# Keys and values of a head pair from three products of high and low parts

## The chip, the cores and the metric

The kernel runs on one core of a Trainium2 chip. TensorE (PE) multiplies, VectorE (DVE) and ScalarE (ACT) do the elementwise work and empty PSUM, GpSimd (POOL) adds a little, and SyncE (SP) issues the DMAs. The metric is the device time of one execution in microseconds; lower is better. Three executions of the kernel before took 2589.12, 2593.80 and 2593.94 us, so the median is 2593.8 us.

## The reference

One inference step of a two-layer decoder: a prompt of 1024 tokens and eight samples of eight new tokens each. Layer 0 mixes tokens by latent attention, layer 1 by causal pooling; a gated convolutional feed-forward layer follows each. The change lies in the prompt part of the attention, of which this is the core:

```python
cq = rms_norm(h @ w_dq, q_norm)
q = (cq @ w_uq).reshape(B, T, N_HEADS, QK_NOPE + QK_ROPE)
kv = h @ w_dkv
ckv = rms_norm(kv[..., :KV_LORA], kv_norm)
...
s = (einsum('bqhk,bsk->bhqs', qb, ckv) + einsum('bqhr,bsr->bhqs', qrb, kr)) * ATTN_SCALE
s = where(key_pos <= qpos, s, -inf)
p = softmax(s)
o = einsum('bhqs,bsk->bqhk', p, ckv)      # then w_uv and w_o
```

The kernel does not attend in the latent space for the prompt. For each head it multiplies the latents `ckv` (256 wide, 1024 tokens) by `w_uk` to get 64-wide keys and by `w_uv` to get 64-wide values.

## The kernel before

The kernel is one program of stages: the condition projection, the projections of the attention (`mla_project_stage`), the attention of the prompt (`mla_prompt_stage`, the stage that the change touches), that of the samples, and a long tail (output projection, feed-forward layers, pooling) which takes about 70% of the span. Every stage ends with a barrier of all engines. On each engine the instructions stand in the order in which the code writes them, and semaphores join the engines.

In the prompt stage the 16 heads are taken as 8 pairs. A pair has 16 steps, one for each block of 128 queries and each of its two heads; step n looks at n//2+1 blocks of keys. The steps are pipelined by hand. At step n PE writes the scores of step n+2 (L1025), then runs one job for the next pair, then on even steps multiplies the probabilities of steps n-2 and n-1 with the values (`values`, L1056), then transposes the probabilities of step n (`turn`, L1041). DVE adds the mask, takes the maximum (L899, L902), normalises (L909, L911) and copies the second half of long transposed rows (`second_half`, L920). ACT takes the exponentials (L829) and copies the first half of the transposed rows (L836). Steps 10 to 14 also carry a piece of a later condition projection (`late_w`, L1070, L1081, `take_late` L941).

The ten jobs of a pair stand at its predecessor's steps 0 to 9, in the order k0, k1, v0, q, q, v1, q, q, q, q. A k job makes keys for 512 tokens (128 x 512, both heads), a v job makes values for 512 tokens in four blocks of 128 tokens (128 x 128 each), and a q job makes queries (384 or 320 columns). ACT empties the bank of a k or v job (L818, L820), DVE that of a q job (L892). All jobs of a pair but the first use one PSUM bank, so the next job waits until that bank is emptied. The jobs of pair 0 have no predecessor: they run by themselves at the head of the stage, in two banks by turns.

The weights of a pair are one row of 1536 columns: 1024 for q, 256 for k and 256 for v. Before the change only the 1024 columns for q are split: ACT rounds them to float32r (`wq_hi`, L807; L858 for pair 0), DVE subtracts (`wq_lo`, L880), and a q job takes three products, high x high, high x low and low x high (L994, L995, L996). The k and v jobs multiply plain float32 weights and latents, at L1001 and L1009. `wq_hi` and `wq_lo` exist once, so the split of pair i+2 waits until all jobs of pair i+1 are done; it stands at step 15 of pair i on both engines, and at step 0 of pair 0 for pair 1. The first instruction of ACT in the stage waits for the tables `rot` and `mask` (L801).

In a row of the trace every product in float32 stands as two weight loads and two matmuls, and every product in float32r as one of each; both are printed as f32.

Of the kernel before, what the change touches and what calls it, by code (L numbers as in the profile page):

```python
# [16 lines left out]
F32R = mybir.dt.float32r  # L17
I32 = mybir.dt.int32
ALU = mybir.AluOpType
# [3 lines left out]
P = 128  # L23
# [629 lines left out]
def mla_prompt_stage(k, m):  # L653
# [2 lines left out]
    STEPS = 2 * QB  # L656
    with ExitStack() as own:
        raw = [m.first_pair, k.sbuf(own, "pair_raw1", [P, PAIR_W])[:]]
        wq_hi = k.sbuf(own, "wq_hi", [P, 2 * QT * P], F32R)
        wq_lo = k.sbuf(own, "wq_lo", [P, 2 * QT * P], F32R)  # L660
        rot = k.sbuf(own, "rot", [P, 2, NT])
        mask = k.sbuf(own, "mask", [P, P])
        by_parity = lambda name, shape: [k.sbuf(own, f"{name}{s}", shape) for s in range(2)]
# [43 lines left out]
        @block.sync  # L707
        def _(sp):
            def load(i):
                if i >= 2:  # L710
                    sp.wait_ge(job_done, 10 * (i - 1))
                sp.dma_start(raw[i % 2], io["pair_w"][i]).then_inc(raw_in[i % 2], 16)

            def load_late(u):
                if u >= 2:
                    sp.wait_ge(late_done, u - 1)
                sp.dma_start(late_w[u % 2][:], io["ada_late"][u]).then_inc(late_in[u % 2], 16)

            sp.dma_start(rot[:], io["rot"]).then_inc(const_in, 16)
            sp.dma_start(mask[:], io["mask"]).then_inc(const_in, 16)  # L720
            load(1)
            sp.dma_start(m.table[:], io["page_table"]).then_inc(table_in, 16)
            for u in range(2):
                load_late(u)
            sp.dma_start(io["kr_out"], m.kr[0:ROPE, :]).then_inc(latent_out, 16)
            sp.dma_start(io["ckv_out"], m.ckv[:]).then_inc(latent_out, 16)
            for i in range(HP):
                if i + 2 < HP:
                    load(i + 2)
                for h in range(LATE_A_PAIR):  # L730
                    u = LATE_A_PAIR * i + h + 2
                    if u < LATE_UNITS:
                        load_late(u)
                if i == HP - 2:
                    sp.wait_ge(table_in, 16)
                    sp.wait_ge(job_done, 10 * HP)
                    for b in range(2):
                        m.load_cache(sp, io, b, m.cache[b], ahead_in)
                    sp.dma_start(m.wuv[:], io["wuv"]).then_inc(ahead_in, 16)
            sp.wait_ge(ahead_in, 16 * (2 * PAGES + 1))  # L740
            sp.dma_start(m.wuk[:], io["wuk"]).then_inc(wuk_in, 16)
            sp.wait_ge(wuk_in, 16)
            sp.wait_ge(latent_out, 32)
# [56 lines left out]
        def _(act):  # L800
            act.wait_ge(const_in, 32)  # L801

            def split(i, s, n):

                act.wait_ge(raw_in[s], n - 16 * (1 - s))
                act.wait_ge(job_done, 10 * i)
                act.activation(wq_hi[:], raw[s][:, 0:2 * QT * P], ACT.Copy).then_inc(wq_hi_ready, 1)  # L807

            def job(i, j, s):
                if not BY_ACT[j]:  # L810
# [44 lines left out]
                    if n in SLOT_OF_JOB and not last:  # L855
                        job(i + 1, SLOT_OF_JOB[n], 1 - s)

            act.activation(wq_hi[:], raw[0][:, 0:2 * QT * P], ACT.Copy).then_inc(wq_hi_ready, 1)  # L858
            for j in range(len(JOBS)):
                job(0, j, 0)  # L860
            exps(0, 0, 0)
# [8 lines left out]
        def _(dve):  # L870
# [1 line left out]
                dve.tensor_copy(keys[s][64:P, 0, :], m.kr[64:P, 0:SEQ])  # L872
                dve.tensor_copy(keys[s][0:64, 1, :], m.kr[0:64, 0:SEQ]).then_inc(keys_init, 1)  # L873

            place_rope(0)
            dve.wait_ge(const_in, 32)

            def split(i, s):
                dve.wait_ge(wq_hi_ready, i + 1)
                dve.tensor_tensor(wq_lo[:], raw[s][:, 0:2 * QT * P], wq_hi[:], ALU.subtract).then_inc(wq_lo_ready, 1)  # L880

            def job(i, j, s):
                if not BY_DVE[j]:
# [60 lines left out]
            def pair(i, s, jj, b, first=False, last=False):  # L944
                most, norm, take, lo = (each_step(i, first, last, *x) for x in
                                        ((1, maxes), (0, normalise), (-2, attended), (-1, second_half)))
                for n in range(STEPS):
# [9 lines left out]
                    if n in SLOT_OF_JOB and not last:  # L957
                        job(i + 1, SLOT_OF_JOB[n], 1 - s)

            split(0, 0)  # L960
            for j in range(len(JOBS)):
                job(0, j, 0)
            place_rope(1)
# [10 lines left out]
        def _(pe):  # L974
            def job(i, j, s):
# [2 lines left out]

                d, a = job_counts(i, max(j - 1, 0)) if isinstance(i, int) and i == 0 else job_counts(i, j)
                if j == 0:  # L980
                    wait(pe, wq_hi_ready, i + 1 if i else 0)
                    wait(pe, late_taken, GROUPS_A_PAIR * (i - 1))
                if j == FIRST_Q:
                    pe.wait_ge(wq_lo_ready, i + 1)
                wait(pe, job_a, a)
                wait(pe, job_d, d)
                kind = JOBS[j][0]
# [9 lines left out]
                elif kind == "k":  # L997
                    half = JOBS[j][1]
                    for t in range(LT):
                        o = 2 * QT * P + t * P  # L1000
                        last = pe.matmul(bank, raw[s][:, o:o + P], m.ckv[:, t, half * 512:(half + 1) * 512],  # L1001
                                         start=t == 0, stop=t == LT - 1)
                else:
                    half = JOBS[j][1]
                    for b in range(4):
                        key = (half * 4 + b) * P
                        for t in range(LT):
                            o = (2 * QT + LT) * P + t * P
                            last = pe.matmul(bank[:, b * P:(b + 1) * P], m.ckv[:, t, key:key + P],  # L1009
                                             raw[s][:, o:o + P], start=t == 0, stop=t == LT - 1)  # L1010
                last.then_inc(job_done, 1)

            def score(N, i, n, s):
# [294 lines left out]
class Latents:  # L1308


    def __init__(self, k, ctx):
# [2 lines left out]
        self.ckv = k.sbuf(ctx, "ckv", [P, LT, NT])  # L1314
        self.kr = k.sbuf(ctx, "kr", [P, NT])
        self.qs = k.sbuf(ctx, "qs", [P, HEADS, NS])
        self.wuk = k.sbuf(ctx, "wuk", [P, HP, KV_LORA])
        self.table = k.sbuf(ctx, "page_table", [1, DEC_B * PAGES], I32)
        self.base = k.nc.sbuf_base
        size = 4 * PAGES * CACHE_W  # L1320
# [1368 lines left out]
```

## Time and profile before

| what | value |
|---|---|
| median of three runs | 2593.8 us (2589.12 to 2593.94) |
| profiled execution: its own time | 2593.91 us |
| profiled execution: span | 2592.1 us |
| mean granted PE clock, of full speed | 0.985 |
| PE busy | 2455.8 us (95%) |
| PE weight loads busy | 2251.8 us (87%) |
| DVE, ACT, POOL busy | 1703.6 (66%), 1277.6 (49%), 315.5 us (12%) |
| prompt stage | about 148 to 660 us of the span |
| one pair of the prompt stage | 62.5 us |

A busy PE is not PE at its peak: matmuls are pipelined, so the recorded duration of one is longer than the distance to the next. What a matmul costs in a dense stretch is read from the distance between starts. A line of the timeline that merges x instructions gives the start of the first and the time to the end of the last; that time, less one duration, over x-1 is the distance.

### The profile page before, as it was taken

The numbers are of one execution on the slowest core, as the hardware profiler recorded it, in microseconds if no ns is written. First come the engines' busy times: TensorE is split into PE (matmuls) and PEld (weight loads), VectorE is DVE, ScalarE is ACT, GpSimd is POOL, SyncE is SP. The second block draws the span as 40 slices with busy tenths as digits, with TensorE's granted clock in tenths as the row PEclk, the third lists the DMA queues.
The fourth block names the chain that finished last, engine by engine and source line by source line (L and its number), as shares of the span: only waits on it lengthen the run. The fifth ranks groups of instructions, "written<-read, shape, count | busy, mean of one in ns | idle before, by whom it ended". The sixth has DMA issues, their size and how long they took to land.

```text
span 2592.1 us, 48326 instructions
## 1 busy us (share of the span) xinstructions
PE 2455.8 (95%) x18588; PEld 2251.8 (87%) x18588; DVE 1703.6 (66%) x3268; ACT 1277.6 (49%) x2909; POOL 315.5 (12%) x341
## 2 busy tenths in 40 slices
PE   5989999999889899999999999999999999999996
PEld 3966767665569889999999999999989999999996
DVE  5445555556324677766668867777785877866666
ACT  4544444434125665444465555555645555544444
POOL 0000000000002331000023113103222401200003
PEclk9999999999999999999999999999999999999998
DMA  6122222226434122222232222223222222232221
GB/s 242 37 95 94 94 94 94 94 82 214 170 128 175 58 82 82 86 86 90 88 100 83 82 67 89 82 82 119 87 70 81 90 82 90 82 125 91 90 90 66
DMA packets 71573, 255.07 MB, mean 98 GB/s; under 512 B 7827, under 2 KB 15379, under 8 KB 64435
## 3 DMA queue, kind: packets, MB, share of 16 engines
q1 hardware_dynamic: 70914, 251.83, 28.6%
q8 instruction: 151, 2.47, 0.4%
q14 instruction: 76, 0.61, 0.1%
q10 hardware_dynamic: 432, 0.15, 0.0%
HBM read 244.88 MB, written 7.07 MB: 97 GB/s over the span
## 4 chain that ended last, share of the span: by engine, by line
PE 52%; DVE 10%; ACT 3%; issue 3%; POOL 2%; DMA 0%; POOLq 0%; ACTq 0%; DVEq 0%
PE psum L2501 10%; PE psum L2500 10%; PE psum L2499 10%; PE psum L2474 5%; PE psum L2476 5%; PE psum L2475 5%; DVE t_conv L2331 3%; DVE t_w_lo L2313 2%; DVE t_y L2363 1%; PE psum L2452 1%; PE psum L2454 1%; PE psum L2027 1%; PE psum L2453 1%; POOL t_stat L1953 1%; DVE t_scaled L1794 1%
## 5 line engine op out<-in xcount | busy, mean ns | idle before, releaser
L2499 PE MATMUL psum<-t_h,t_w_hi 128*128 128x272 f32 x2816 | 817.0, 290 | 3.2 <-DVE t_w_lo L2313 3.2
L2501 PE MATMUL psum<-t_h,t_w_lo 128*128 128x272 f32 x2816 | 813.7, 289 | 0.0
L2500 PE MATMUL psum<-t_h,t_w_hi 128*128 128x272 f32 x2816 | 812.4, 288 | 0.0
L2499 PEld LDWEIGHTS psum<-t_h,t_w_hi 128*128 128x128 f32 x2816 | 532.0, 189 | 4.6 <-DVE t_w_lo L2313 3.4
L2500 PEld LDWEIGHTS psum<-t_h,t_w_hi 128*128 128x128 f32 x2816 | 532.3, 189 | 1.1
L2501 PEld LDWEIGHTS psum<-t_h,t_w_lo 128*128 128x128 f32 x2816 | 532.1, 189 | 0.0
L2331 DVE SCALAR_TENSOR_TENSOR t_conv<-t_u,t_taps,t_conv 128x272 f32<-128x272 f32 (+2 forms) x528 | 338.9, 642 | 152.4 <-ACT t_conv L2235 146.2
L2474 PE MATMUL psum<-t_g_hi,t_w_hi 128*128 128x272 f32 x1408 | 410.1, 291 | 25.3 <-DVE t_w_lo L2313 15.7
L2363 DVE TENSOR_TENSOR t_y<-psum,t_y 128x272 f32<-128x272 f32 x640 | 279.5, 437 | 201.8 <-PE psum L2476 197.2
L2475 PE MATMUL psum<-t_g_lo,t_w_hi 128*128 128x272 f32 x1408 | 405.3, 288 | 0.0
L2476 PE MATMUL psum<-t_g_hi,t_w_lo 128*128 128x272 f32 x1408 | 404.7, 287 | 0.0
L2313 DVE TENSOR_TENSOR t_w_lo<-t_raw,t_w_hi 128x1024 fp32r<-128x1024 f32 x280 | 343.5, 1227 | 79.9 <-ACT t_w_hi L2204 79.8
L2204 ACT ACTIVATE t_w_hi<-t_raw 128x1024 fp32r<-128x1024 f32 x280 | 298.9, 1068 | 83.8 <-PE psum L2476 77.3
L1953 POOL TENSOR_TENSOR t_stat<-t_stat,t_sq 128x272 f32<-128x272 f32 x196 | 186.5, 954 | 1137.8 <-ACT t_sq L1733 1129.3
L2474 PEld LDWEIGHTS psum<-t_g_hi,t_w_hi 128*128 128x128 f32 x1408 | 265.4, 189 | 33.7 <-DVE t_w_lo L2313 19.3
L2475 PEld LDWEIGHTS psum<-t_g_lo,t_w_hi 128*128 128x128 f32 x1408 | 266.0, 189 | 0.0
L2476 PEld LDWEIGHTS psum<-t_g_hi,t_w_lo 128*128 128x128 f32 x1408 | 265.9, 189 | 0.0
L2226 ACT ACTIVATE t_u<-psum 128x272 f32<-128x272 f32 x352 | 130.4, 370 | 186.5 <-PE psum L2501 186.3
L2247 ACT ACTIVATE t_g_hi<-t_conv 128x272 fp32r<-128x272 f32 x176 | 76.0, 432 | 272.5 <-DVE t_conv L2343 272.5
L2235 ACT ACTIVATE t_conv<-psum,t_taps 128x272 f32<-128x272 f32 x352 | 204.6, 581 | 0.0
L836 ACT ACTIVATE prob_t<-psum 128x512 f32<-128x512 f32 (+3 forms) x128 | 66.2, 517 | 223.9 <-PE psum L1041 222.5
L1025 PE MATMUL psum<-keys,q 128*128 128x512 f32 (+3 forms) x384 | 150.0, 500 | 3.4 <-DVE keys L873 2.1
(214 smaller groups left out, 3508.1 us busy)
## 6 DMA issues: line engine op xcount, KB each, us to landing
t_raw<-in_ffn_w SPq DMA_DIRECT2D x264, 512.0 KB, 3.4
late_w<-in_ada_late SPq DMA_DIRECT2D x40, 1024.0 KB, 4.8
cache<-in_cache SPq DMA_DIRECT2D x64, 320.0 KB, 4.8
ada_w<-in_ada_w SPq DMA_DIRECT2D x8, 1024.0 KB, 18.6
t_raw<-in_wo SPq DMA_DIRECT2D x16, 512.0 KB, 3.3
x<-in_x SPq DMA_DIRECT2D x2, 2176.0 KB, 11.6
proj_raw<-in_proj_w SPq DMA_DIRECT2D x7, 512.0 KB, 3.8
out_x_out<-x SPq DMA_DIRECT2D x3, 1088.0 KB, 6.7
```

What stands on the lines that cost most here:

```text
L1953: pool.tensor_tensor(acc, acc, t.sq[:, r % 2, :], ALU.add).then_inc(t.added, 1)
L2204: act.activation(t.w_hi[slot(s, n)][:], t.raw[o % 2][:], ACT.Copy).then_inc(t.hi_ready, 1)
L2235: act.activation(t.conv[s][:, lc * T:lc * T + T], bank[:, 0:T], ACT.Identity, bias=t.taps[:, layer, m, 3:4], scale=t.taps[:, layer, m, 2:3 ...
L2313: dve.tensor_tensor(t.w_lo[i][:], t.raw[o % 2][:], t.w_hi[i][:], ALU.subtract).then_inc(t.lo_ready, 1)
L2331: dve.scalar_tensor_tensor(prompt, u[:, tap + first:tap + last], by, prompt, ALU.mult, ALU.add)\
L2363: dve.tensor_tensor(y, down_bank(r)[:, 0:T], y, ALU.add).then_inc(t.acc_done, 1)
L2474: pe.matmul(bank, t.w_hi[i][:, o], hi, start=e == 0, stop=False)
L2475: pe.matmul(bank, t.w_hi[i][:, o], lo, start=False, stop=False)
L2476: last = pe.matmul(bank, t.w_lo[i][:, o], hi, start=False, stop=e == 1)
L2499: pe.matmul(bank, t.w_hi[s][:, o], hi, start=kt == 0, stop=False)
L2500: pe.matmul(bank, t.w_hi[s][:, o], lo, start=False, stop=False)
L2501: last = pe.matmul(bank, t.w_lo[s][:, o], hi, start=False, stop=kt == KT - 1)
```

## The change

The 1536 columns of a pair's weights are all split now (`pair_w_hi`, `pair_w_lo`), and the latents of the prompt are split once, at the head of the stage, in two halves of 512 tokens (`ckv_hi` by ACT, `ckv_lo` by DVE). A k or v job takes three float32r products where it took one float32 product. The first job of a pair waits for the low part of the weights (before: for the high part, and only the first q job waited for the low part). At the head DVE places the rotated keys (`place_rope(0)`) after the splits and no longer ahead of them. `ckv_hi` shares its place in memory with `wuk`, so SP's load of `wuk` at the end waits for the last job. The jobs' wait for `late_taken` goes for all pairs but the first, for which its value asks for nothing; DVE runs the split that the job now waits for behind `take_late` in its own order.

```diff
-        wq_hi = k.sbuf(own, "wq_hi", [P, 2 * QT * P], F32R)
-        wq_lo = k.sbuf(own, "wq_lo", [P, 2 * QT * P], F32R)
+        wq_hi = k.sbuf(own, "pair_w_hi", [P, PAIR_W], F32R)
+        wq_lo = k.sbuf(own, "pair_w_lo", [P, PAIR_W], F32R)
+        ckv_hi, ckv_lo = m.ckv_hi, k.sbuf(own, "ckv_lo", [P, LT, SEQ], F32R)
...
             sp.wait_ge(ahead_in, 16 * (2 * PAGES + 1))
+            sp.wait_ge(job_done, 10 * HP)
             sp.dma_start(m.wuk[:], io["wuk"]).then_inc(wuk_in, 16)
...
-                act.activation(wq_hi[:], raw[s][:, 0:2 * QT * P], ACT.Copy).then_inc(wq_hi_ready, 1)
+                act.activation(wq_hi[:], raw[s][:, 0:PAIR_W], ACT.Copy).then_inc(wq_hi_ready, 1)
...
-            act.activation(wq_hi[:], raw[0][:, 0:2 * QT * P], ACT.Copy).then_inc(wq_hi_ready, 1)
+            act.activation(ckv_hi[:, :, 0:512], m.ckv[:, :, 0:512], ACT.Copy).then_inc(ckv_hi_ready, 1)
+            act.activation(wq_hi[:], raw[0][:, 0:PAIR_W], ACT.Copy).then_inc(wq_hi_ready, 1)
+            act.activation(ckv_hi[:, :, 512:SEQ], m.ckv[:, :, 512:SEQ], ACT.Copy).then_inc(ckv_hi_ready, 1)
...
-            place_rope(0)
...
-                dve.tensor_tensor(wq_lo[:], raw[s][:, 0:2 * QT * P], wq_hi[:], ALU.subtract).then_inc(wq_lo_ready, 1)
+                dve.tensor_tensor(wq_lo[:], raw[s][:, 0:PAIR_W], wq_hi[:], ALU.subtract).then_inc(wq_lo_ready, 1)
...
+            def split_latents(half):
+                cols = slice(half * 512, (half + 1) * 512)
+                dve.wait_ge(ckv_hi_ready, half + 1)
+                dve.tensor_tensor(ckv_lo[:, :, cols], m.ckv[:, :, cols], ckv_hi[:, :, cols], ALU.subtract)\
+                   .then_inc(ckv_lo_ready, 1)
+
+            split_latents(0)
             split(0, 0)
+            split_latents(1)
+            place_rope(0)
...
                 if j == 0:
-                    wait(pe, wq_hi_ready, i + 1 if i else 0)
+                    pe.wait_ge(wq_lo_ready, i + 1)
+                if i == 0 and j < 2:
+                    pe.wait_ge(ckv_lo_ready, j + 1)
                     wait(pe, late_taken, GROUPS_A_PAIR * (i - 1))
-                if j == FIRST_Q:
-                    pe.wait_ge(wq_lo_ready, i + 1)
...
-                        last = pe.matmul(bank, raw[s][:, o:o + P], m.ckv[:, t, half * 512:(half + 1) * 512],
-                                         start=t == 0, stop=t == LT - 1)
+                        ch, cl = (c[:, t, half * 512:(half + 1) * 512] for c in (ckv_hi, ckv_lo))
+                        pe.matmul(bank, wq_hi[:, o:o + P], ch, start=t == 0, stop=False)
+                        pe.matmul(bank, wq_hi[:, o:o + P], cl, start=False, stop=False)
+                        last = pe.matmul(bank, wq_lo[:, o:o + P], ch, start=False, stop=t == LT - 1)
...
-                            last = pe.matmul(bank[:, b * P:(b + 1) * P], m.ckv[:, t, key:key + P],
-                                             raw[s][:, o:o + P], start=t == 0, stop=t == LT - 1)
+                            ch, cl = (c[:, t, key:key + P] for c in (ckv_hi, ckv_lo))
+                            out = bank[:, b * P:(b + 1) * P]
+                            pe.matmul(out, ch, wq_hi[:, o:o + P], start=t == 0, stop=False)
+                            pe.matmul(out, ch, wq_lo[:, o:o + P], start=False, stop=False)
+                            last = pe.matmul(out, cl, wq_hi[:, o:o + P], start=False, stop=t == LT - 1)
```

The head of the stage on DVE, from its entry into the stage on, before (`wq_lo` is the low part of pair 0's q weights, whose raw row lies in `x`; `keys` rows are `place_rope`):

```order
L872 COPY keys<-kr 64x1024
L873 COPY keys<-kr 64x1024
L880 TENSOR_TENSOR wq_lo<-x,wq_hi 128x1024
L892 TENSOR_TENSOR q<-psum,rot 128x384 x2
L890 TENSOR_TENSOR qs<-psum,rot 128x64
```

and with the change:

```order
L967 TENSOR_TENSOR ckv_lo<-ckv,ckv_hi 128x2x512
L884 TENSOR_TENSOR pair_w_lo<-x,pair_w_hi 128x1536
L967 TENSOR_TENSOR ckv_lo<-ckv,ckv_hi 128x2x512
L877 COPY keys<-kr 64x1024
L878 COPY keys<-kr 64x1024
L896 TENSOR_TENSOR q<-psum,rot 128x384 x2
```

Two splits of latents have come in around the split of the weights, which is half as wide again, and the copies of `place_rope` stand behind all three.

On PE, the end of k1 and the whole of v0 of pair 1 (`turn` and the scores of a later step stand between them), before:

```order
L1001 MATMUL psum<-ckv,pair_raw 128x512 x2
L1041 MATMUL psum<-ident,prob 128x128
L1025 MATMUL psum<-keys,q 128x384
L1009 MATMUL psum<-pair_raw,ckv 128x128 x8
L1056 MATMUL psum<-prob_t,vals 64x128 x2
```

and with the change the same place, from the last product of k1 to the first three of v0's 24:

```order
L1017 MATMUL psum<-ckv_hi,pair_w_lo 128x512
L1059 MATMUL psum<-ident,prob 128x128
L1043 MATMUL psum<-keys,q 128x384
L1026 MATMUL psum<-pair_w_hi,ckv_hi 128x128
L1027 MATMUL psum<-pair_w_lo,ckv_hi 128x128
L1028 MATMUL psum<-pair_w_hi,ckv_lo 128x128
```

The order around the jobs is as it was; inside them 2 rows of a k job have become 6 and 8 rows of a v job 24.

## Rows read from the trace of the kernel before

**Rows 1.** Busy by engine, pair 1's stretch: start:end, length, PE, PEld, DVE, ACT, POOL, PEclk, DMA

```profile
238.00:300.00 62.00, 59.52 (x462) 42.89 (x461) 34.54 (x86) 25.42 (x57) 0.00 (x0) 1.00 0.27 97
```

**Rows 2.** Waits of PE in 236 to 300 us: us in total, times, longest

```profile
PE psum L1056 <- DVE prob_t L920: 1.0, 1, 1.0
PE psum L1009 <- ACT keys L818: 0.5, 1, 0.5
```

**Rows 3.** Timeline of PE at the start of pair 1: start, us, instructions merged

```profile
238.02 1.88 PE L1001 MATMUL psum<-ckv,x 128*128 128x512 f32 x4
240.03 1.97 PE L1056 MATMUL psum<-prob_t,vals 128*64 128x128 f32 x32
...
242.53 1.88 PE L1001 MATMUL psum<-ckv,x 128*128 128x512 f32 x4
...
245.70 2.05 PE L1009 MATMUL psum<-x,ckv 128*128 128x128 f32 x16 [0.53 <-ACT keys L818]
```

**Rows 4.** Timeline of DVE at the same place

```profile
237.14 1.22 DVE L880 TENSOR_TENSOR wq_lo<-x,wq_hi 128x1024 fp32r<-128x1024 f32 x1
238.28 0.29 DVE L899 TENSOR_TENSOR psum<-psum,mask 128x128 f32<-128x128 f32 x1
...
239.20 0.68 DVE L920 COPY prob_t<-psum 128x512 f32<-128x512 f32 x1
```

**Rows 5.** Timeline of ACT at the same place

```profile
236.06 1.05 ACT L807 ACTIVATE wq_hi<-x 128x1024 fp32r<-128x1024 f32 x1
...
244.45 1.20 ACT L818 ACTIVATE keys<-psum 64x512 f32<-64x512 f32 x2 [1.42 <-PE psum L1001]
```

**Rows 6.** Groups by line and form, 235 to 800 us: busy us, mean ns, idle before

```profile
L1009 PE MATMUL psum<-x,ckv 128*128 128x128 f32 x96 | 12.0, 278 | 1.6 <-ACT keys L818 1.6
...
L1001 PE MATMUL psum<-ckv,x 128*128 128x512 f32 x24 | 11.3, 592 | 0.0
...
L2372 DVE TENSOR_TENSOR t_h<-x,t_h 128x544 fp32r<-128x544 f32 x16 | 10.4, 718 | 0.6 <-ACT t_h L2254 0.6
...
L2254 ACT ACTIVATE t_h<-x 128x544 fp32r<-128x544 f32 x16 | 9.1, 644 | 3.8 <-PEq L136 3.8
```

**Rows 7.** Timeline of all engines at the head of the stage

```profile
148.00 6.54 PE L1001 MATMUL psum<-ckv,x 128*128 128x512 f32 x8 [4.04 <-PEq L136]
...
153.06 1.06 ACT L858 ACTIVATE wq_hi<-x 128x1024 fp32r<-128x1024 f32 x1 [8.94 <-DMA mask<-in_mask]
...
155.26 2.05 PE L1009 MATMUL psum<-x,ckv 128*128 128x128 f32 x16 [0.72 <-ACT keys L818]
```

**Rows 8.** Windows at the head and at pair 0's start, columns as in rows 1

```profile
152.00:154.00 2.00, 2.00 (x4) 0.67 (x2) 0.00 (x0) 0.94 (x1) 0.00 (x0) 0.56 0.93 373
154.00:156.00 2.00, 1.28 (x8) 0.74 (x7) 1.23 (x1) 1.95 (x5) 0.00 (x0) 1.00 1.03 435
...
176.00:178.00 2.00, 2.00 (x3) 0.75 (x3) 1.91 (x6) 0.46 (x2) 0.00 (x0) 0.58 0.00 0
```

**Rows 9.** Timeline, float32r products of 384 columns, second and last of 24

```profile
157.32 0.34 PE L995 MATMUL psum<-cq_lo,wq_hi 128*128 128x384 f32 x1
...
161.14 0.33 PE L996 MATMUL psum<-cq_hi,wq_lo 128*128 128x384 f32 x1
```

**Rows 10.** Timeline, few columns on 128 x 128 weights: weight loads of L1081, L1273; matmuls of L1081

```profile
655.74 0.52 PEld L1081 LDWEIGHTS psum<-fold,late_rows 128*128 128x128 f32 x4 [0.98 <-ACT late_rows L843]
...
655.75 0.62 PE L1081 MATMUL psum<-fold,late_rows 128*128 128x18 f32 x4 [0.50 <-ACT late_rows L843]
...
674.93 0.41 PEld L1273 LDWEIGHTS psum<-ckv,q_lat 128*128 128x128 f32 x3 [0.24 <-issue]
```

**Rows 11.** Line L996, weight loads of float32r: ns least/median/most, first and last start

```profile
L996 PEld LDWEIGHTS psum<-cq_hi,wq_lo x192: 187/188/188, 157.3 to 586.6; 128*128 128x128 f32 x192
```

**Rows 12.** Timeline at step 0 of pair 0: the split of pair 1, its k0 and k1

```profile
174.54 1.04 ACT L807 ACTIVATE wq_hi<-pair_raw 128x1024 fp32r<-128x1024 f32 x1
...
175.71 2.90 PE L1001 MATMUL psum<-ckv,pair_raw 128*128 128x512 f32 x4
```

More of the change, by code:

```diff
@@ L658, in mla_prompt_stage @@
         raw = [m.first_pair, k.sbuf(own, "pair_raw1", [P, PAIR_W])[:]]
-        wq_hi = k.sbuf(own, "wq_hi", [P, 2 * QT * P], F32R)
-        wq_lo = k.sbuf(own, "wq_lo", [P, 2 * QT * P], F32R)
+        wq_hi = k.sbuf(own, "pair_w_hi", [P, PAIR_W], F32R)
+        wq_lo = k.sbuf(own, "pair_w_lo", [P, PAIR_W], F32R)
+        ckv_hi, ckv_lo = m.ckv_hi, k.sbuf(own, "ckv_lo", [P, LT, SEQ], F32R)
+        ckv_hi_ready, ckv_lo_ready = k.sem("ckv_hi_ready"), k.sem("ckv_lo_ready")
         rot = k.sbuf(own, "rot", [P, 2, NT])
@@ L1316, in __init__ @@
         self.qs = k.sbuf(ctx, "qs", [P, HEADS, NS])
+        room = k.nc.sbuf_base
         self.wuk = k.sbuf(ctx, "wuk", [P, HP, KV_LORA])
+        self.ckv_hi = k.nc.alloc_sbuf_tensor_at("ckv_hi", [P, LT, SEQ], F32R, offset=room)
         self.table = k.sbuf(ctx, "page_table", [1, DEC_B * PAGES], I32)
```

## The prediction

> **What bounds the kernel now.** I read the page first (PE is busy 95% of the span), then the windows by stage, the waits of PE inside one pair, and the timelines of PE, DVE and ACT around the k and v jobs. In a pair's stretch PE is busy 59.52 of 62.00 us at the full clock, DVE 34.54 and ACT 25.42 [rows 1]. So in the prompt stage PE is the bound, and what a job gains or loses on PE goes straight into the span, unless it falls into a wait of PE. There are few waits: 1.0 us for DVE's copy of transposed probabilities at the late steps, and 0.5 us ahead of v0 for ACT, which empties k1's bank [rows 2]. The second follows the end of k1, so it moves with k1 and takes nothing up. The first comes about because PE and DVE hand each other work at steps 13 to 15; both arrive later together, so it takes nothing up either. The stages after the prompt stage stand behind a barrier and only shift.
>
> **Prices of a product.** In float32 a k job is 4 matmuls of 512 columns in 1.88 us [rows 3]; less one duration of 0.59 [rows 6], over 3, they stand 0.43 us apart, so 4 x 0.43 = 1.72 us. A v job is 16 matmuls of 128 columns in 2.05 us [rows 3]; less one duration of 0.28 [rows 6], over 15, they stand 0.118 apart, so 1.88 us. In float32r the 384-column products of q stand (161.14 - 157.32) / 22 = 0.1736 us apart [rows 9], 0.452 ns a column. No float32r product of this trace has under 272 columns.
>
> **The k jobs.** 512 columns lie beyond 384 by a third only, so I take 512 x 0.452 ns = 0.231 us a product. Six make 1.39 us against 1.72: each k job gains 0.33 us, at the full clock.
>
> **The v jobs.** Here 24 products of 128 columns take the place of 16 matmuls, and the price is not in the trace. The low end is the column rate, 128 x 0.452 = 0.058 us. The high end is a product that costs as much as a whole float32 product of that size, 2 x 0.118 = 0.236 us. The nearest rows are others of 128 x 128 weights with few columns to stream: L1081 streams 18 columns, and yet its weight loads come (0.52 - 0.19) / 3 = 0.11 us apart; L1273 streams 64 and shows (0.41 - 0.19) / 2 = 0.11 [rows 10]. So a load of 128 x 128 weights of four bytes has a floor of about 0.11 us, whatever streams behind it, and the record of a float32r load is as long, 0.19 us [rows 11]. I therefore take 0.113 us, between that floor of 0.11 and the 0.118 of v's own matmuls: 24 x 0.113 = 2.71 us against 1.88, a loss of 0.83 us a job. With 16 v jobs in the stage (two at the head, two in each of pairs 0 to 6) this is **+13.3 us**; with 0.107 to 0.118 it is +11 to +15.
>
> The Trainium skill, "TensorE: Matmul & The Clock Gate", section "Back-to-back issue gap", speaks of some 81 ns for each matmul of 128 columns in a stream of weight loads and matmuls. By that a v job would take 24 x 0.081 = 1.94 us and the 16 jobs would lose 1 us instead of 13. Rows 10 speak against it for weights of four bytes.
>
> **The wider split, pairs 1 to 6.** The widths 544 and 1024 give the slopes: ACT (1048 - 644) / 480 = 0.84 ns a column, DVE (1224 - 718) / 480 = 1.05 [rows 4 to 6]. So 512 more columns cost ACT 0.43 and DVE 0.54 us. Before, ACT splits from 236.06, DVE from 237.14 (behind `take_late`), and PE starts k0 at 238.02 without waiting for DVE [rows 3 to 5]. After, ACT ends at 237.54, DVE runs from 237.57 to 239.33, and k0 waits for it until 239.40, 1.4 us later. Queued on DVE behind the split are the mask and maximum of step 1 (238.28) and the copy of the second half (239.20): all come 0.97 us later, and `values` on PE, at 240.03 before, waits for that copy and goes at about 241.0. k0 ends at 239.40 + 1.39 = 240.8 and is hidden in this, so its gain is lost. Then k1 gains its 0.33, ACT empties its bank in the same 1.2 us [rows 5], and v0 starts 0.95 - 0.33 = 0.62 us late. Six such places: **+3.7 us**. The ends are +0.3 each (if DVE catches up 0.3 in the steps between) and +1.1 (if k0's whole delay stays and k1 gains nothing), 1.8 to 6.6 together.
>
> **Step 0 of pair 0.** There k0 starts at 175.71, as soon as ACT has the high part, and DVE makes the low part beside it [rows 12]. After, ACT ends at 174.54 + 1.48 = 176.02, DVE at 177.8, and k0 starts 2.15 us late. The clock is at 0.58 in 176 to 178 [rows 8]; before, k0 streamed through that stretch in about 2.7 us (2.90 with its last latency), so at the low clock six products of 0.43 take 2.6 us and gain little. k1 waits for ACT to empty k0's bank, then gains 0.33. I take **+1.6 us**, with +0.3 (clock up at once) and +2.5 as ends.
>
> **The head.** Before, PE starts k0 at once, at 148.00, and runs 8 matmuls at the low clock in 6.54 us while ACT waits until 153.06 for the tables [rows 7]; the clock is 0.56 in 152 to 154 and full from 154 on [rows 8]. v0 starts at 155.26 [rows 7]. After, k0 and k1 need both splits, so nothing hides the wait for the tables. ACT: half the latents (1024 columns, 1.05 us) to 154.1, the weights (1.48) to 155.55, the other half to 156.6. DVE: 1.22 us from 154.15, then the weights from 155.6 to 157.35; the second half follows by 158.5, in time for k1. So PE starts at 157.4. It has stood since the barrier, so the clock is low, and before it stayed low for about 6 us of work. Twelve products at 0.43 (512 columns at 1.2 GHz) to 0.46 (twice 0.231) take 5.3 us, and v0 starts at 162.7: **+7.4 us**. If the clock were full at once it would be 157.4 + 2.8 = 160.2, +4.9; at 0.46 throughout +7.7. `place_rope(0)` runs from 158.5 to 159.9 on DVE, ahead of the first q result, at no cost. SP's new wait is for a job count that the loads ahead of it have already waited for, at no cost. Both covers are long; without them each would cost its own 1.4 us or less.
>
> **Sum.** 13.3 + 3.7 + 1.6 + 7.4 = +26.0 us. The profiled execution took 2593.91 us (span 2592.1, 1.8 around it), which is the median of 2593.8 within 0.1. So 2593.9 + 26.0 = **2619.9 us**, with own bounds 2593.9 + 18 = 2612 and 2593.9 + 32 = 2626.
>
> **Rivals.** A difference under 0.2% (5.2 us) is about what a measurement of this kernel cannot tell from no change.
>
> A. The weight load is no floor for float32r, and a v product costs its columns: 24 x 0.058 = 1.39 us, a gain of 0.49 a job, -7.8 in all; 12.7 - 7.8 = +4.9, 2598.8 us. For it: float32r rows from 272 to 384 columns go by the column. Against: rows 10. By the page named above it would be 2593.9 + 12.7 + 1 = 2607.6. I give 0.08 to prices of 0.07 to 0.10 us (2604 to 2610) and 0.03 to 0.058 itself.
>
> B. Narrow float32r products fall back to the speed of float32: 0.236 us, 5.66 us a v job, +3.78 each, +60.5 in all, and 2593.9 + 12.7 + 60.5 = 2667 us. For it: no narrow product in the trace excludes it. Against: nothing in the trace shows a step in the price of a float32r product. Chance 0.12.
>
> C. Faster: the price is the column rate and the splits are hidden, because DVE catches up between `take_late` and the copy, and the clock rises early at the head. Then 4.9 at the head, -7.8 for v, and -0.33 for each of the 14 k jobs in the pairs, -4.6: -7.5, 2586.4 us. It decides only if the v price is under about 0.06 us. Chance 0.03.
>
> D. The forecast's mechanism, dearer: each v product at 0.118 to 0.135, or the delayed splits reaching further steps: 2626 to 2634. Chance 0.06. The forecast itself, 2612 to 2626, has 0.68.
>
> **How the numbers follow.** The forecast, D and the dearer part of A make 0.82, from 2604 to 2634; left out are B above, and 0.058 and C below. Faster by over 0.2%: C, 0.03. Within 0.2%: A at 0.058, 0.03. Slower: the rest, 0.94.
>
> **What would show it.** In the trace of after, the products of L1026 to L1028 should stand 0.11 to 0.12 us apart (0.06 is A, over 0.2 is B); those of L1015 to L1017 0.23. PE should first work in the stage at about 157.4, and v0 should start at about 162.7. A pair should take 62.5 + 0.6 + 1.7 = 64.8 us. At each of six pair starts PE should wait 1.4 us for DVE's `pair_w_lo`, and DVE's copy should come a microsecond late. If pairs are 64.8 us long with other parts, the sum was right by luck.

## The result and the profile after

| what | before | after |
|---|---|---|
| median of four runs | 2593.57 us (2589.12 to 2593.94) | 2617.3 us (2614.09 to 2621.67) |
| profiled execution: its own time, span | 2593.91, 2592.1 us | 2614.09, 2612.2 us |
| mean granted PE clock | 0.985 | 0.982 |
| start of the span to the first DMA issue of the prompt stage | 147.9 us | 140.8 us |
| prompt stage, from there to the first matmul of the sample stage | 513.8 us | 540.0 us |
| one pair of the prompt stage | 62.53 us | 64.88 us |

The ratio is 1.0101, with a 95% interval of 1.0087 to 1.0115: the kernel is slower by 1.0%, 23.7 us. It was measured a second time, unchanged, beside the experiments: 2619.95 us, 1.0108 (1.0093 to 1.0122).

The page's first part for the kernel after (busy us, share, instructions) shows why totals don't tell the story: PE is busy only 2.3 us longer over the whole span, DVE 7.5, ACT 4.4.

```profile
PE 2458.1 (94%) x18748; PEld 2268.6 (87%) x18748; DVE 1711.1 (66%) x3270; ACT 1282.0 (49%) x2911; POOL 314.3 (12%) x341
```

The windows of the prompt stage alone, before and after (columns as in [rows 1]), tell it. There PE is busy 9.3 us longer and stands idle 16.9 us longer, 26.2 together; ahead of the stage it is busy 7.6 us less (115.27 before, 107.64 after), which hides most of the 9.3 in the total.

```profile
147.94:661.77 513.83, 486.49 (x3712) 348.45 (x3713) 284.31 (x684) 205.23 (x456) 0.00 (x0) 0.99 0.31 113
140.79:680.82 540.03, 495.81 (x3873) 368.88 (x3873) 291.02 (x686) 210.40 (x458) 0.00 (x0) 0.98 0.30 107
```

The timeline of PE at the start of pair 1 (start, us, instructions merged, idle time before), which answers to [rows 3]:

```profile
242.46 0.60 PE L1043 MATMUL psum<-keys,q 128*128 128x256 f32 x2
244.25 0.50 PE L1015 MATMUL psum<-ckv_hi,pair_w_hi 128*128 128x512 f32 x1 [1.19 <-DVE pair_w_lo L884]
244.59 0.40 PE L1016 MATMUL psum<-ckv_lo,pair_w_hi 128*128 128x512 f32 x1
...
245.54 0.39 PE L1017 MATMUL psum<-ckv_hi,pair_w_lo 128*128 128x512 f32 x1
245.87 1.97 PE L1074 MATMUL psum<-prob_t,vals 128*64 128x128 f32 x32
...
251.19 0.33 PE L1026 MATMUL psum<-pair_w_hi,ckv_hi 128*128 128x128 f32 x1 [0.53 <-ACT keys L821]
251.36 0.28 PE L1027 MATMUL psum<-pair_w_lo,ckv_hi 128*128 128x128 f32 x1
...
253.81 0.27 PE L1028 MATMUL psum<-pair_w_hi,ckv_lo 128*128 128x128 f32 x1
254.02 0.44 PE L1074 MATMUL psum<-prob_t,vals 128*64 128x128 f32 x4
```

Two more rows of the kernel before, the scores just ahead of k0 and the `values` behind v0, are needed to compare:

```profile
237.59 0.60 PE L1025 MATMUL psum<-keys,q 128*128 128x256 f32 x2
...
247.68 0.44 PE L1056 MATMUL psum<-prob_t,vals 128*64 128x128 f32 x4
```

Three things are to be seen. k0 waits 1.19 us for DVE's split, where it waited for nothing before. Its products follow each other by (245.54 - 244.59) / 4 = 0.24 us, 0.23 by the rows of k1. The products of v0 stand (253.81 - 251.36) / 22 = 0.111 us apart, so the job takes 2.83 us up to the next `values` (254.02 - 251.19), where it took 1.98 before (247.68 - 245.70).

DVE at the same place, which answers to [rows 4]: the split is 1.76 us long, and all that stands behind it, down to the copy that `values` waits for, comes later.

```profile
242.44 1.76 DVE L884 TENSOR_TENSOR pair_w_lo<-x,pair_w_hi 128x1536 fp32r<-128x1536 f32 x1 [0.50 <-ACT pair_w_hi L810]
244.11 0.29 DVE L903 TENSOR_TENSOR psum<-psum,mask 128x128 f32<-128x128 f32 x1
...
245.04 0.68 DVE L924 COPY prob_t<-psum 128x512 f32<-128x512 f32 x1
```

The waits of PE in one pair, 242 to 306.9 us (us in total, times, longest), hold one more entry than [rows 2], and it is the new one:

```profile
PE psum L1015 <- DVE pair_w_lo L884: 1.2, 1, 1.2
PE psum L1074 <- DVE prob_t L924: 1.0, 1, 1.0
...
PE psum L1026 <- ACT keys L821: 0.5, 1, 0.5
```

The head of the stage, all engines, which answers to [rows 7]. PE, which before stood 4.04 us across the barrier and began at once, stands 13.34 us and begins 9.35 us into the stage:

```profile
140.79 0.33 SPq L721 DMA_DIRECT2D rot<-in_rot  x1
...
145.86 1.06 ACT L861 ACTIVATE ckv_hi<-ckv 128x1024 fp32r<-128x1024 f32 x1 [8.90 <-DMA mask<-in_mask]
...
148.32 1.76 DVE L884 TENSOR_TENSOR pair_w_lo<-x,pair_w_hi 128x1536 fp32r<-128x1536 f32 x1
...
150.14 0.79 PE L1015 MATMUL psum<-ckv_hi,pair_w_hi 128*128 128x512 f32 x1 [13.34 <-DVE pair_w_lo L884]
...
154.15 0.39 PE L1017 MATMUL psum<-ckv_hi,pair_w_lo 128*128 128x512 f32 x1
...
154.37 0.30 PE L1026 MATMUL psum<-pair_w_hi,ckv_hi 128*128 128x128 f32 x1
```

**Where the time went.** All times below are taken from the entry into the stage (147.94 before, 140.79 after), since the stages ahead of it differ by 7.15 us between the two executions.

| place | before | after | later by |
|---|---|---|---|
| k0 of pair 0 begins | 0.06 | 9.35 | 9.29 |
| v0 of pair 0 begins | 7.32 | 13.58 | 6.26 |
| first scores of pair 0 | 25.06 | 33.14 | 8.08 |
| v0 of pair 1 begins | 35.23 | 45.53 | 10.30 |
| v0 of each later pair, from that of the pair before | 62.53 | 64.88 | 2.35 |
| end of the stage | 513.8 | 540.0 | 26.2 |

Per pair, 2 x 0.85 us belong to the v jobs and the remaining 0.64 to the start of the next pair. The whole is 10.30 up to v0 of pair 1, then 7 x 1.70 for the v jobs of pairs 1 to 7 and 6 x 0.64 for the starts of pairs 2 to 7, 26.0 us, against 26.2 measured.

### The profile page after: what moved, and what is told of

It reads as the page before. It is cut to its first block, busy times and chain, and to the rows that moved or that the text cites. A ratio compares the mean times of both kernels' runs of the same rounds, so it can differ in the third digit from the quotient of the medians.

```text
span 2612.2 us, 48645 instructions
## 1 busy us (share of the span) xinstructions
PE 2458.1 (94%) x18748; PEld 2268.6 (87%) x18748; DVE 1711.1 (66%) x3270; ACT 1282.0 (49%) x2911; POOL 314.3 (12%) x341
## 4 chain that ended last, share of the span: by engine, by line
PE 51%; DVE 10%; ACT 3%; issue 3%; POOL 2%; DMA 0%; POOLq 0%; ACTq 0%; DVEq 0%
PE psum L2521 10%; PE psum L2520 10%; PE psum L2519 10%; PE psum L2494 5%; PE psum L2496 5%; PE psum L2495 5%; DVE t_conv L2351 3%; DVE t_w_lo L2333 2%; DVE t_y L2383 2%; POOL t_stat L1973 1%; PE psum L2474 1%; PE psum L2472 1%; PE psum L2047 1%; PE psum L2473 1%; DVE t_scaled L1814 1%
```

## The experiments

The theory was the forecast's: narrow float32r products pay the load of their weights, the wide split delays six pair starts, and the head waits for both splits. The rivals were that something else around the v jobs makes the pairs longer (their wait, contention, DVE's split alone); that the price of a product goes by its columns, or is one price per instruction, and does not come from the load; and that the split's delay is no loss, because k gains it back. Each experiment starts from the kernel after, unless said otherwise; the ratios are against the kernel before.

| kernel | median us | ratio (95%) | prompt stage | pair |
|---|---|---|---|---|
| v jobs in float32 | 2603.16 | 1.0048 (1.0033 to 1.0063) | 525.9 | 63.17 |
| k jobs in float32 | 2621.24 | 1.0106 (1.0087 to 1.0124) | 545.3 | 65.51 |
| split a step earlier | 2607.41 | 1.0063 (1.0044 to 1.0083) | 532.8 | 63.39 |
| head in float32 | 2610.02 | 1.0060 (1.0039 to 1.0082) | 531.9 | 64.88 |
| v over 256 columns, one run | 2623.52 | | 546.1 | 65.33 |
| k alone, head in float32, early split | 2587.3 | 0.9991 (0.9979 to 1.0003) | 510.2 | 61.67 |
| before, with early split | 2589.23 | 0.9996 (0.9986 to 1.0006) | 513.4 | 62.33 |
| after again | 2619.95 | 1.0108 (1.0093 to 1.0122) | 542.3 | 64.88 |

### The v jobs in float32

```diff
-    pe.matmul(out, ch, wq_hi[:, o:o + P], start=t == 0, stop=False)
-    pe.matmul(out, ch, wq_lo[:, o:o + P], start=False, stop=False)
-    last = pe.matmul(out, cl, wq_hi[:, o:o + P], start=False, stop=t == LT - 1)
+    last = pe.matmul(bank[:, b * P:(b + 1) * P], m.ckv[:, t, key:key + P],
+                     raw[s][:, o:o + P], start=t == 0, stop=t == LT - 1)
```

> The changed kernel with the v jobs back to one plain float32 product (16 matmuls a job in place of 24); k jobs, splits and waits stay. In the trace of the changed kernel the prompt stage, from its first DMA issue to the first product of the sample stage, takes 540.0 us against 513.8 before, and 24 products of a v job stand 0.111 us apart. If the narrow float32r product pays for its weight load, 16 jobs give back 16 x 0.85 = 13.6 us: stage 526.4, time about 2604, pair period 64.87 - 1.7 = 63.2. Rival: the loss sits in the splits and waits, and v jobs only fill them: stage stays at 538 to 540.

The pair fell by 1.71 us, twice 0.85, and the stage by 14.1, as did the time (2617.3 - 2603.16 = 14.1). A v job stands in the timeline of PE as it did before the change:

```profile
247.00 2.05 PE L1024 MATMUL psum<-x,ckv 128*128 128x128 f32 x16 [0.53 <-ACT keys L821]
248.99 0.44 PE L1071 MATMUL psum<-prob_t,vals 128*64 128x128 f32 x4
```

The v jobs alone are more than half of the loss; it is the product itself that costs, since the wait ahead of it (0.53 us) is the same.

### The v products over 256 columns

```diff
-    out = bank[:, b * P:(b + 1) * P]
-    pe.matmul(out, ch, wq_hi[:, o:o + P], start=t == 0, stop=False)
+    o = (2 * QT + LT) * P
+    out = bank[:, b % 2 * 2 * P:(b % 2 + 1) * 2 * P]
+    pe.matmul(out, ch, wq_hi[:, o:o + 2 * P], start=t == 0, stop=False)
```

(the same for the other two products)

> The changed kernel with each of the 24 products of a v job streaming 256 columns in place of 128, on the same weights; two blocks of tokens then share one place in the bank, so the values (and the attention of the prompt) are not those of the reference. If the load of 128 x 128 float32r weights sets the distance, double the columns fit under nearly the same distance: 256 x 0.452 = 0.116 us against 0.111, +0.1 us a job, stage about 541.5. Rival: narrow float32r products run at about half the column rate (0.111 for 128 columns): 0.22 us each, +2.7 us a job, stage about 583.

This separates the two readings of 0.111 us: the load of the weights, which stays as it was, and the columns streamed, which are doubled. The timeline of PE:

```profile
256.29 0.28 PE L1028 MATMUL psum<-pair_w_lo,ckv_hi 128*128 128x256 f32 x1
...
257.83 0.28 PE L1029 MATMUL psum<-pair_w_hi,ckv_lo 128*128 128x256 f32 x1
```

There are 13 steps between the two: (257.83 - 256.29) / 13 = 0.118 us, and the pair grew by 0.45 us. By the column it would have grown by 48 x 0.111 = 5.3. Twice the columns cost 7% more, so in the 128-column product the columns do not set the distance. This run alone doesn't tell the load from a price that every instruction pays, whatever it loads; a row of [rows 3] does. There `values` runs 32 float32 matmuls of 128 columns in 1.97 us on weights of 128 x 64, half as wide: less one duration of 0.27, over 31, they stand 0.055 us apart. So an instruction with its load can take half of 0.111 us, and it is the load of the full 128 x 128 weights that the columns hide behind. The stage is 6.1 us longer than that of the kernel after, where under 2 was expected: 7 x 0.45 = 3.2 are the pairs, 1.3 are the head, where all twelve k products stood 0.43 us apart, and 1.5 the last `values` of the stage, at a clock of 0.50 in 686 to 688 us (3.45 us in place of 1.97). The last two have nothing to do with the edit; they come back below.

### The k jobs in float32

```diff
-    pe.matmul(bank, wq_hi[:, o:o + P], ch, start=t == 0, stop=False)
-    pe.matmul(bank, wq_hi[:, o:o + P], cl, start=False, stop=False)
-    last = pe.matmul(bank, wq_lo[:, o:o + P], ch, start=False, stop=t == LT - 1)
+    last = pe.matmul(bank, raw[s][:, o:o + P], m.ckv[:, t, half * 512:(half + 1) * 512],
+                     start=t == 0, stop=t == LT - 1)
```

> The changed kernel with the k jobs back to one plain float32 product (4 matmuls of 512 columns a job in place of 6); v jobs, splits and waits stay. If a k job of three products gains 0.33 us, this costs 7 x 0.33 for k1, up to 0.2 us each for k0 (hidden behind the copy of the second half in part), and at the head about 2.5 us (8 x 0.853 at the low clock against 4.2 us): +5 to +7, stage 545 to 547, time about 2623. Rival: k gains nothing, since PE waits for ACT behind it anyway: stage 540 and time as the changed kernel.

The wait for the split is left as it is, so the difference is k alone. The pair grew by 0.63. The timeline of PE:

```profile
251.68 1.98 PE L1014 MATMUL psum<-ckv,x 128*128 128x512 f32 x4 [1.19 <-DVE pair_w_lo L884]
253.60 1.97 PE L1072 MATMUL psum<-prob_t,vals 128*64 128x128 f32 x32
```

From the start of k0 to `values` it is 1.92 us here and 1.62 in the kernel after (245.87 - 244.25), so k0's shorter products are worth 0.30 us, and k1's 0.33. The forecast had called k0's gain lost behind DVE's copy. It is not quite so: k0's end and the copy come at the same time, and with a slower k0 PE would be later still. The stage grew by 5.3 us, inside the expected 5 to 7, but partly by luck: the head cost 0.6 us where 2.5 were expected, since the eight products there stood 0.85 us apart only up to the fourth, and a pair cost 0.63 where 0.33 to 0.53 were. The median rose by 3.9 us, and the two intervals overlap; it is the trace that shows what k is worth.

### The split a step earlier

ACT splits at step 14 in place of 15, and DVE ahead of the last `second_half` and `take_late`, right behind the normalisation of step 15.

```diff
-    if n == STEPS - 1 and i + 2 < HP:     # ACT
+    if n == STEPS - 2 and i + 2 < HP:
...
     norm(n)                               # DVE
+    if n == STEPS - 1 and i + 2 < HP:
+        split(i + 2, s)
...
-    if n == STEPS - 1 and i + 2 < HP:
-        split(i + 2, s)
```

> The changed kernel with the split of pair i+2 moved up: on ACT to the end of step 14, on DVE to step 15 between the normalisation and the copy of the second half, where DVE stood idle 1.56 us; PE's first k job waits for late_taken again. If the pair starts pay for the wide split on DVE (PE waits 1.2 us for it and the copy comes a microsecond late), six pair starts give back 0.6 to 0.9 us each: stage 540.0 - 4 to 5.4 = 535 to 536, pair period 64.0 to 64.3, time about 2612. Rival: the split is as late there, because it pushes back the copies that PE waits for at steps 14 and 15: period 64.9 or more.

DVE's split now starts at 238.47 and ends 3 us ahead of k0 (243.20); DVE's timeline:

```profile
238.47 1.76 DVE L884 TENSOR_TENSOR pair_w_lo<-x,pair_w_hi 128x1536 fp32r<-128x1536 f32 x1
240.15 0.68 DVE L924 COPY prob_t<-psum 128x512 f32<-128x512 f32 x1
```

The wait for `pair_w_lo` is gone from PE's waits of one pair (240 to 303.4 us):

```profile
PE psum L1074 <- DVE prob_t L924: 1.0, 1, 1.0
...
PE psum L1026 <- ACT keys L821: 0.5, 1, 0.5
```

The pair fell by 1.49 us where 0.6 to 0.9 was expected. The stage fell by 7.2 us and not by 6 x 1.49 = 8.9: v0 of pair 1 came 0.4 us later than in the kernel after, and the last `values` of the stage took 3.33 us in place of 1.97, as in some other runs below. To see what the extra was, the same move was made in the kernel before.

### The kernel before with the early split

> The kernel before with only the split of pair i+2 (1024 columns) moved up in the same way. It tells how much of the k-only run comes from moving the split. If values waits at a pair start for the copy behind the split, each of six pair starts gains 0.2 to 0.3 us: stage 512 to 512.6, time 2592. Rival: nothing, stage 513.8.

Its pair is 62.33 us against 62.53. From the start of k0 to `values` it is 1.81 us here (236.31 - 234.50) and 2.01 in the kernel before (240.03 - 238.02, [rows 3]):

```profile
234.50 1.88 PE L1001 MATMUL psum<-ckv,x 128*128 128x512 f32 x4
236.31 1.97 PE L1056 MATMUL psum<-prob_t,vals 128*64 128x128 f32 x32
```

So the kernel before already paid 0.2 at each pair start for a copy that came late behind the narrow split. The stage fell by only 0.4 us, to 513.4 where 512 to 512.6 was expected: of the 6 x 0.2 = 1.2, 0.8 went at step 0 of pair 0, which the edit leaves as it was; k0 took 3.71 us there at a clock of 0.50, where it had taken 2.90. With that saving the pair of the early split closes: 62.33 + 1.70 (two v jobs) - 0.66 (two k jobs) = 63.37, measured 63.39. So a wide split in the old place costs 1.49 us a pair start against one that is hidden; of these the kernel before paid 0.2, k0 and k1 give back 0.66, and 0.63 is left, which is the loss seen between before and after. The k gains are there in either place, as the run with k in float32 shows; only with the split hidden do they come out as a net gain. In the time of the whole kernel the 0.2 us a pair is too little to see (0.9996).

### The head in float32

Pair 0 makes its keys and values from plain float32 operands, as before the change, so PE need not wait for the splits; latents are split later, beside the q jobs.

```diff
-    act.activation(ckv_hi[:, :, 0:512], m.ckv[:, :, 0:512], ACT.Copy).then_inc(ckv_hi_ready, 1)
     act.activation(wq_hi[:], raw[0][:, 0:PAIR_W], ACT.Copy).then_inc(wq_hi_ready, 1)
-    act.activation(ckv_hi[:, :, 512:SEQ], m.ckv[:, :, 512:SEQ], ACT.Copy).then_inc(ckv_hi_ready, 1)
...
-    if j == 0:
+    if j == (FIRST_Q if first == 0 else 0):
         pe.wait_ge(wq_lo_ready, i + 1)
...
+    if i == 0:
+        last = pe.matmul(bank, raw[s][:, o:o + P], m.ckv[:, t, half * 512:(half + 1) * 512],
+                         start=t == 0, stop=t == LT - 1)
+        continue
```

> The changed kernel with the k and v jobs of pair 0 as plain float32 products that wait for no split, as before; the latents are split beside the q jobs of pair 0. If the head pays for the splits (PE starts 9.35 us after entry in place of 0.06), v0 starts 7.3 us after entry in place of 13.6: 6.3 given back, and 2 x 0.85 for the two v jobs: stage 540.0 - 8.0 = 532, time about 2609. Rival: the head is bound by the tables' DMA anyway, as ACT can empty no bank before 5 us: under 3 us given back, stage over 537.

PE begins at once and v0 7.7 us into the stage, where it began 7.3 in the kernel before and 13.6 after; the pairs stay at 64.88:

```profile
148.30 6.57 PE L1016 MATMUL psum<-ckv,x 128*128 128x512 f32 x8 [4.04 <-PEq L136]
155.97 2.05 PE L1030 MATMUL psum<-x,ckv 128*128 128x128 f32 x16 [1.10 <-ACT keys L821]
```

The stage is 531.9 us, 8.1 less than after: some 5.9 for the wait (13.58 - 7.7) and 1.7 for the two v jobs of pair 0, which are in float32 again; 0.4 of the rest lies at step 0 of pair 0.

### The gains without the losses

The v jobs and the head in float32, only q and k weights split (1280 columns), and the split early. If the reasons are right, this keeps what the change gains, 2 x 0.33 us a pair, and loses nothing.

> k jobs of pairs 1 to 7 in three products, all v jobs and the k jobs of pair 0 in plain float32, 1280 columns split, the split of the later pairs moved up as in the early-split run. If each term is sized right: 14 k jobs gain 0.33 each (-4.6), pair starts without a wait for DVE (-0.3 each, -1.8), step 0 of pair 0 loses 1.5: stage 513.8 - 4.9 = 509, pair period 61.6, time 2588 to 2589 against 2593.6 before. Rival: the early split and the wait for the latents cost what k gains: stage 513 to 515, time as before.

The pair is 61.67 us, 0.86 under the kernel before (0.66 for k, 0.2 for the early split), and the stage 510.2, 3.6 less. Of the 6 x 0.86 = 5.2 us, 1.5 are given back ahead of v0 of pair 1, which begins 36.8 us into the stage (183.37 - 146.6) against 35.2 before: at step 0 of pair 0 the first job now waits for the low part of the weights (before: for the high part alone), and both parts are a quarter wider:

```profile
176.20 0.79 PE L1023 MATMUL psum<-ckv_hi,pair_w_hi 128*128 128x512 f32 x1 [1.46 <-DVE pair_w_lo L886]
```

In the profiled execution the sample stage, which is unchanged, was 3.4 us longer than in that of before. The time's ratio is 0.9991 with an interval that holds 1. So the gain is shown in the pairs of the trace and not in the time; a version shown to be faster than the kernel before was not found.

### The kernel after, again

> The changed kernel once more. In its first trace the prompt stage grew by 26.2 us, the condition stage ahead of it was 7.15 us shorter (PE at the full clock from about 31 us, where before it stayed at the low one until 45 us), the sample stage 3.3 longer. If the stages outside vary by when the clock rises, the prompt stage is 540.0 within 1 us again while the stages around it may come out otherwise, and the time lies between 2614 and 2622. Rival: the shorter front belongs to the changed kernel: it is 140.8 us long again.

The pair is 64.88 again, and the front is 142.3 us long, not 140.8. The stage is 2.3 us longer, where 1 was expected at most, for two reasons that rows show. At the head the twelve k products stand 0.43 us apart to the end, so v0 begins 14.58 us into the stage (156.90 - 142.32) and not 13.58:

```profile
151.61 0.80 PE L1015 MATMUL psum<-ckv_hi,pair_w_hi 128*128 128x512 f32 x1 [13.28 <-DVE pair_w_lo L884]
...
156.47 0.63 PE L1017 MATMUL psum<-ckv_hi,pair_w_lo 128*128 128x512 f32 x1
156.90 0.31 PE L1026 MATMUL psum<-pair_w_hi,ckv_hi 128*128 128x128 f32 x1
```

And the last `values` of the stage takes 3.41 us in place of 1.97; the clock is 0.50 in 680 to 682 us.

## Why the prediction was right

| term | forecast | measured |
|---|---|---|
| v product, distance | 0.113 us | 0.111 |
| k product, distance | 0.231 us | 0.23 |
| sixteen v jobs | +13.3 us | 16 x 0.85 = +13.6 |
| six pair starts | +3.7 us | 6 x 0.64 = +3.8 |
| step 0 of pair 0 | +1.6 us | 10.30 - 8.08 = +2.2, second time +1.85 |
| head | +7.4 us | +6.3, second time +7.3 |
| prompt stage | +26.0 us | +26.2, second time +28.5 |

**The v jobs.** The step that decided the sign was the price of a product that was not in the trace: the weight load as the floor, read from rows with 18 and 64 columns [rows 10]. It held. With the columns doubled and the weights the same, the distance went from 0.111 to 0.118 only, and with float32 back in the v jobs, 14.1 us came back. Rival A (0.058), rival B (0.236) and rival C, which needed a price under 0.06, fall with this. So does the price by the Trainium skill, "TensorE: Matmul & The Clock Gate", section "Back-to-back issue gap": its 81 ns for 128 columns is not what float32r products took here, 111 ns. The Trainium skill, the same page, section "LDWEIGHTS (loading the stationary operand)", gives the time of a weight load as its columns / 1.2, an estimate of 107 ns for 128 columns; with 111 ns for 128 x 128 weights at the full clock the trace agrees with that. The Trainium skill has only the columns of the weights count, and there the distances go another way: 64 products on weights of 64 x 128 (L1250, shown in the last section) stand 0.056 us apart, (3.79 - 0.27) / 63. Half the weights came at half the distance here, whichever side was halved; why is not shown.

One step of the rivals doesn't follow from the forecast's own prices. At 0.10 us a v product the sixteen jobs lose 8.3 us, which gives 2614.9 and not 2610; rival A's dearer part overlapped with the forecast.

**The pair starts.** Counted from the scores that PE writes just ahead of k0 (237.59 before, 242.46 after), k0 starts 0.43 and 1.79 us later, so it is delayed by 1.36 (forecast 1.38); `values` 2.44 and 3.41, delayed by 0.97 (forecast 0.97); v0 8.11 and 8.73, delayed by 0.62 (forecast 0.62; its chain, 0.97 - 0.33, gives 0.64). The wait that the profile shows, 1.19, is shorter than the delay, since it counts only from the end of the scores. The chain was right step by step: split, then mask and copy behind it on DVE, then `values`. Only the remark that k0's gain is lost needs the correction above: it is worth 0.30 us, because k0's end and the copy coincide. Where the copy is long done, in the run with the early split, `values` follows the start of k0 by 1.66 us, and here by 1.62.

**Step 0 of pair 0.** The start of k0 was right: from the first scores it is 2.71 us before (175.71 - 173.00) and 4.86 after (178.79 - 173.93), 2.15 late as forecast. k0 takes the same time in both (2.74 and 2.73 us up to the next `turn`; the forecast had it gain 0.1). What was mis-sized in this execution is k1, for which the full clock and a gain of 0.33 had been assumed: from its start to v0 it is 3.27 us before (183.17 - 179.90) and 3.32 after (186.32 - 183.00). The windows of the kernel after (start:end, length, PE, PEld, DVE, ACT, POOL, PEclk, DMA) show the clock at half until 182, and k1 begins at 183.00, still slow:

```profile
178.00:180.00 2.00, 1.21 (x3) 1.02 (x4) 1.90 (x7) 0.46 (x2) 0.00 (x0) 0.50 0.00 0
180.00:182.00 2.00, 2.00 (x7) 1.51 (x6) 0.69 (x3) 0.24 (x1) 0.00 (x0) 0.50 0.00 0
182.00:184.00 2.00, 1.78 (x5) 0.93 (x5) 0.72 (x2) 1.67 (x5) 0.00 (x0) 0.54 0.00 0
```

Before, the clock was full from 178 on, ahead of k1 at 179.90:

```profile
178.00:180.00 2.00, 1.26 (x6) 0.55 (x4) 1.50 (x5) 1.31 (x3) 0.00 (x0) 1.00 0.00 0
```

In the second profile of the same kernel the clock was full before k1's second product, and k1 gained its 0.32 (2.95 us from its start to v0):

```profile
185.83 0.50 PE L1015 MATMUL psum<-ckv_hi,pair_w_hi 128*128 128x512 f32 x1 [0.46 <-ACT keys L821]
...
188.78 0.33 PE L1026 MATMUL psum<-pair_w_hi,ckv_hi 128*128 128x128 f32 x1 [0.53 <-ACT keys L821]
```

Step 0 then costs 12.02 - 10.17 = 1.85 us. So the place of the low stretch moves between executions, and with it this term by some tenths of a microsecond; in the kernel before it moves too, by 0.8 (10.17 there, 10.97 in the run with the early split, which has the same step 0).

**The head.** PE began 9.35 us into the stage (forecast 157.4 - 147.94 = 9.5). The twelve products were to stay at the low clock for 5.3 us. In the second profile they did (156.90 - 151.61 = 5.29); in the first the distance fell from 0.43 to 0.23 us after the seventh product, and v0 came a microsecond sooner; no run shows why. The two windows of the first in which it rose:

```profile
150.00:152.00 2.00, 1.86 (x4) 1.49 (x5) 1.96 (x4) 0.00 (x0) 0.00 (x0) 0.50 1.08 287
152.00:154.00 2.00, 2.00 (x8) 1.62 (x7) 0.64 (x1) 0.89 (x2) 0.00 (x0) 0.72 0.95 348
```

**The total.** In the first profile the stage came within 0.2 us of the forecast partly by luck: the head was forecast 1.1 us too dear, the v jobs 0.3 and step 0 0.6 too cheap. The stage grew by 26.2 us and the medians by 23.7 (28.9 between the second pair of medians, 2619.95 and 2591.07). In the two profiled executions the span grew by 20.1 us: 26.2 in the stage, 7.15 less ahead of it, 1.05 more behind it, in stages whose code did not change. That the difference of the medians comes from there too is likely and not shown. The forecast of 2619.9 stands between the two measurements of the kernel after, 2617.3 and 2619.95.

## What to carry to other kernels

Splitting a float32 product into three float32r products pays where each weight load is used for many columns (512: six products of 0.23 us for four matmuls of 0.43) and loses where it is used for few (128: twenty-four of 0.111 for sixteen of 0.118); count the weight loads first, and read their floor from any row that streams few columns. A split that feeds the first job of a pair can hold up PE, though the vector engines are half idle: in its late place the wide one cost 1.49 us a pair. Place it a step earlier than the job that needs it. Where the first product of a stage must wait for a split, as at this head, nothing covers the wait (9.3 us), and here the clock was at 0.50 in the window in which PE started.

## What the runs showed of the hardware

**The clock's record and the products do not always agree.** In the condition projection ahead of the change (its code is the same in all kernels), 16 matmuls of L242 took 3.64 us in the kernel before and 1.92 in the kernel after. There are four such groups with short products between them; three of the four are shorter after, and with what lies between, the first product of the attention's projections begins at 46.22 us in place of 53.36. That is all but 0.01 of the 7.15 us by which the front is shorter. The short products (L253, 9 columns on 128 x 128 weights) stand 0.21 us apart before and 0.11 after, so the floor of the weight load doubles there too. The timeline of PE before, and its window from 30 to 46 us (columns as in [rows 1]):

```profile
32.44 3.64 PE L242 MATMUL psum<-ada_w,cond_wide 128*32 128x512 f32 x16
```

```profile
30.00:46.00 16.00, 13.90 (x64) 6.93 (x68) 5.59 (x6) 3.61 (x6) 0.00 (x0) 1.00 0.50 210
```

The same two of the kernel after:

```profile
31.94 1.92 PE L242 MATMUL psum<-ada_w,cond_wide 128*32 128x512 f32 x16
```

```profile
30.00:46.00 16.00, 9.79 (x83) 5.12 (x80) 7.40 (x12) 5.46 (x9) 0.00 (x0) 0.93 0.53 213
```

And of the kernel with its k jobs in float32:

```profile
37.51 3.64 PE L242 MATMUL psum<-ada_w,cond_wide 128*32 128x512 f32 x16
```

```profile
30.00:46.00 16.00, 13.48 (x68) 6.23 (x72) 5.83 (x7) 4.04 (x6) 0.00 (x0) 0.59 0.50 209
```

The same 3.64 us stand under a clock of 1.00 in one and of 0.59 in the other. A record of the clock may be missing in the kernel before, so that its products too ran at the lower level (1.2 of 2.4 GHz); no run settles that, nor why the clock stays low there in some executions and not in others. Where the column and the distance of like products disagree, the distance is the one that makes the time.

**Stages that the change doesn't touch move by microseconds.** The stretch ahead of the prompt stage is 140.3 to 148.2 us over the ten profiles, with no tie to the edit: 140.8 and 142.3 are of the same kernel. Behind the barrier of the sample stage the first 64 products take 3.79 us before,

```profile
661.77 3.79 PE L1250 MATMUL psum<-qs,wuk 64*128 64x64 f32 x64 [1.65 <-PEq L136]
```

and 5.88 us after:

```profile
680.82 5.88 PE L1268 MATMUL psum<-qs,wuk 64*128 64x64 f32 x64 [1.66 <-PEq L136]
```

In seven of the ten profiles the last `values` of the prompt stage takes 1.97 us, in three 3.33 to 3.45. So a stage that grew by 26.2 and 28.5 us can stand beside medians that grew by 23.7 and 28.9, and the working of a change has to be tested on its own stage.
